# Loading x in two halves on two DMA queues in an eight-core decoder block

### What is the reference?

```python
def rmsnorm(x, g):
    return x * lax.rsqrt(jnp.mean(x * x, axis=-1, keepdims=True) + EPS) * g

h = rmsnorm(x, norm_mix_g)                       # x: 256 tokens x 1024 features
b_gate, c_gate, h_c, q, k, v = split(h @ w_in)   # six times 512 columns
y_conv = b_gate * causal_dwconv3(c_gate * h_c)
y_attn = attention(q, k, v)                      # 8 heads of 64, causal
x = x + concat(rmsnorm(y_conv), rmsnorm(y_attn)) @ w_out
# PEER: 8 heads, each picks 16 of 16384 experts for every token
qry = rmsnorm(x) @ w_query
s1, s2 = qry[first half] @ sub_keys1, qry[second half] @ sub_keys2
experts, g = the 16 best sums of the 16 best of s1 and the 16 best of s2, softmax of them
x = x + sum(g * gelu(expert_down[experts] . rmsnorm(x)) * expert_up[experts])
return rmsnorm(x, final_norm_g)
```

### What does the change do?

The 28 small columns move from the end of each row to its front. ScalarE's queue loads the small columns with the first four feature blocks (4208 bytes of a row), and SyncE's queue loads the other four (4096 bytes of a row) ahead of its first pair of weights. Blocks 4 to 7 are multiplied by their gains after a wait for the second load. ScalarE's wait stands ahead of block 5, VectorE's ahead of block 4. Everything else is as before; the later uses of x_T come after these.

```diff
@@ -19,6 +19,7 @@
 COLUMNS = 2 * KC + 3 * HC
+SPLIT_X = COLUMNS + KC // 2 * T
@@ -84,8 +85,8 @@
         x_cols = sb("x_cols", [P, KC * T + COLUMNS])
-        x_T = x_cols[:, 0:KC * T].rearrange("p (k t) -> p k t", t=T)
-        cols = x_cols[:, KC * T:KC * T + COLUMNS]
+        x_T = x_cols[:, COLUMNS:].rearrange("p (k t) -> p k t", t=T)
+        cols = x_cols[:, 0:COLUMNS]
@@ -287,6 +288,7 @@
+            sp.dma_start(x_cols[:, SPLIT_X:], all_T[:, SPLIT_X:]).then_inc(x_rest_loaded, 16)
             for n in range(0, UNITS, 2):
                 if loaded_by_act(n):
                     continue
@@ -353,13 +355,15 @@
         @block.scalar
         def _(act):
-            act.dma_start(x_cols[:, :], all_T).then_inc(x_loaded, 16)
+            act.dma_start(x_cols[:, 0:SPLIT_X], all_T[:, 0:SPLIT_X]).then_inc(x_loaded, 16)
             for n in range(0, RING, 2):
                 if loaded_by_act(n):
                     load_pair(act, n)
             act.preload_act_table(ACT.Sqrt)
             act.wait_ge(x_loaded, 16)
             for k in range(1, KC, 2):
+                if k == KC // 2 + 1:
+                    act.wait_ge(x_rest_loaded, 16)
                 act.activation(h_T[:, k, :], x_T[:, k, :], ACT.Copy, scale=g_mix[:, k:k + 1]).then_inc(h_by_act, 1)
@@ -492,6 +496,8 @@
             dve.wait_ge(x_loaded, 16)
             for k in range(0, KC, 2):
+                if k == KC // 2:
+                    dve.wait_ge(x_rest_loaded, 16)
                 dve.tensor_scalar(h_T[:, k, :], x_T[:, k, :], g_mix[:, k:k + 1], None, ALU.mult).then_inc(h_by_dve, 1)
@@ -942,7 +948,7 @@
     def feature_major(rows):
         features = rows.T.reshape(KC, P, len(rows)).transpose(1, 0, 2).reshape(P, -1)
-        return np.ascontiguousarray(np.concatenate([features, columns], axis=1))
+        return np.ascontiguousarray(np.concatenate([columns, features], axis=1))
```

More of the change, by code:

```diff
@@ L209, in block_kernel @@
         keys_loaded = [sem(f"keys_loaded{r}") for r in range(ROUNDS)]
-        x_loaded, gains_loaded, own_turned, own_ready, out_stored = map(
-            sem, ("x_loaded", "gains_loaded", "own_turned", "own_ready", "out_stored"))
+        x_loaded, x_rest_loaded, gains_loaded, own_turned, own_ready, out_stored = map(
+            sem, ("x_loaded", "x_rest_loaded", "gains_loaded", "own_turned", "own_ready", "out_stored"))
         unit_used, memsets_done, iota_ready, consts_ready, tri_ready = map(
```

### What did one profiled run look like?

One profiled execution on the slowest core, in us unless ns is written; L12 is line 12 of the kernel. 1 busy time (PEld: TensorE's weight loads), 2 busy tenths in 40 slices (PEclk: granted clock), 3 DMA queues, 4 the chain that ended last, 5 costly groups with the idle time before them and its releaser, 6 DMA issues.

```text
span 193.1 us, 2157 instructions; the slowest of 8 cores (190.4 to 193.1 us)
## 1 busy us (share of the span) xinstructions
PE 100.0 (52%) x844; PEld 52.9 (27%) x844; DVE 88.3 (46%) x215; ACT 39.4 (20%) x72; POOL 48.3 (25%) x43
## 2 busy tenths in 40 slices
PE   0049989999997655344227001674034430443852
PEld 0037977874443322112003000121001110111521
DVE  1027797200126500983340889884443535343451
ACT  0154927213232311041005012100000000000031
POOL 1000270400000000287330003533534434347000
PEclk9999999999999999975555555555555555555885
DMA  5999999999999999999999999999999999999940
GB/s 143 260 299 341 322 339 346 329 328 365 326 338 350 339 345 343 322 374 322 317 321 338 334 345 321 329 348 339 343 355 336 346 345 334 343 341 331 268 168 27
DMA packets 9090, 61.11 MB, mean 317 GB/s; under 512 B 1012, under 2 KB 1140, under 8 KB 2168
## 3 DMA queue, kind: packets, MB, share of 16 engines
q0 software_dynamic: 4896, 33.56, 51.2%
q1 hardware_dynamic: 3320, 21.12, 32.7%
q10 hardware_dynamic: 864, 6.31, 10.1%
HBM read 60.85 MB, written 0.13 MB: 316 GB/s over the span
## 4 chain that ended last, share of the span: by engine, by line
DMA 63%; PE 18%; POOL 7%; issue 5%; ACT 3%; DVE 2%; POOLq 1%; another core or an unknown queue 1%; ACTq 0%; DVEq 0%
DMA ring<-in_experts,expert 37%; DMA ring<-in_stream 20%; DMA ring<-in_experts,late_rows 5%; POOL ring L335 5%; PE psum L702 4%; PE psum L783 2%; PE psum L763 2%; PE psum L764 2%; PE psum L765 2%; POOL lo L272 1%; POOL ring L345 1%; ACT hi L370 1%; POOLq L76 1%; ACT squares_keys L379 1%; DVE ring L653 1%
## 5 line engine op out<-in xcount | busy, mean ns | idle before, releaser
L702 PE MATMUL psum<-ring,spread 128*32 128x256 f32 x256 | 30.2, 617 | 59.9 <-DVE spread L660 57.7
L335 POOL DMA_INDIRECT ring<-in_experts,expert x30 | 35.6, 1187 | 96.8 <-PE psum L702 55.7
L653 DVE SCALAR_TENSOR_TENSOR ring<-ring,x_wide 128x1024 f32<-128x1024 f32 x32 | 39.0, 1227 | 36.6 <-DMA ring<-in_experts,expert 35.2
L702 PEld LDWEIGHTS psum<-ring,spread 128*32 128x32 f32 x256 | 9.2, 153 | 79.8 <-DVE spread L660 73.2
L450 ACT ACTIVATE gelu<-dots,stats 128x2 f32<-128x2 f32 (+1 forms) x17 | 5.0, 295 | 79.6 <-DVE ring L653 79.6
L702 PE MATMUL psum<-ring,ffn_T 128*32 128x256 f32 x128 | 10.1, 432 | 11.5 <-DMA ring<-in_stream 11.0
L272 POOL TENSOR_TENSOR lo<-ring,hi 128x1024 fp32r<-128x1024 f32 x3 | 7.2, 2398 | 29.8 <-ACT hi L370 29.8
L717 PE MATMUL psum<-h_T,ring 128*128 128x256 f32 x16 | 5.5, 516 | 12.4 <-DVE h_T L495 12.4
L370 ACT ACTIVATE hi<-ring 128x1024 fp32r<-128x1024 f32 x7 | 7.3, 1053 | 4.4 <-DMA ring<-in_stream 2.5
L522 DVE TENSOR_REDUCE stats<-psum 128x2 f32<-128x512 f32 x1 | 0.7, 692 | 16.2 <-PE psum L804 16.2
L702 PEld LDWEIGHTS psum<-ring,ffn_T 128*32 128x32 f32 x128 | 3.5, 117 | 17.0 <-DMA ring<-in_stream 14.7
(11 more groups left out here) (163 smaller groups left out, 148.3 us busy)
## 6 DMA issues: line engine op xcount, KB each, us to landing
ring<-in_stream SPq DMA_DIRECT2D x18, 1024.0 KB, 21.3
ring<-in_stream ACTq DMA_DIRECT2D x5, 1024.0 KB, 32.0
x_cols<-in_all_T ACTq DMA_DIRECT2D x1, 1038.0 KB, 11.1
squares_keys<-in_keys SPq DMA_DIRECT2D x2, 512.0 KB, 14.1
ring<-in_stream SPq DMA_DIRECT2D x2, 512.0 KB, 19.9
ring<-in_experts,expert POOLq DMA_INDIRECT x30, 11.8
out_x<-x_att SPq DMA_DIRECT2D x1, 128.0 KB, 1.7
ring<-in_experts,late_rows POOLq DMA_INDIRECT x4, 11.4
```

Source lines behind the costliest of these rows:

```text
L335: pool.indirect_dma_start(ring[:, 2 * home(g):2 * home(g) + 2, :].rearrange("p a d -> p (a d)"), None, experts, bass.IndirectOffsetOnAxis( ...
L653: dve.scalar_tensor_tensor(down_of(g), down_of(g), 1.0, x_wide[:, :, :].rearrange("p c n -> p (c n)"), ALU.mult, ALU.mult, accum_out=dots[ ...
L702: done = pe.matmul(target[c * OWN:(c + 1) * OWN, :], left, rows[:, c * QUARTER:(c + 1) * QUARTER], start=start, stop=stop)
```

### How fast was the old version?

| what | value |
| --- | --- |
| time, median of 3 runs | 195.84 us (194.94 to 196.18) |
| the profiled execution, slowest core (2) | span 193.1 us |
| spans of the eight cores | 190.4 to 193.1 us |
| busy: PE, DVE, POOL, ACT | 100.0, 88.3, 48.3, 39.4 us |
| DMA | 61.11 MB, mean 317 GB/s |
| x_cols load | 1038.0 KB, median 11.1 us from issue to landing |
| a pair of the stream, SyncE's / ScalarE's queue | 1024.0 KB, 21.3 / 32.0 us from issue to landing |
| chain that ended last | DMA 63%, PE 18%, POOL 7%, issue 5%, ACT 3%, DVE 2% |

### What was expected?

The prediction took the DMA engines, full from about 3 us on with unchanged bytes, to bound the kernel. Its only credit was early DMA time: 195.84 - 0.5 = 195.3 us, range 194.2 to 196.5.

### What happened to the run time?

Run time went up by 0.7%.

| | before | after |
| --- | --- | --- |
| time, median of 6 runs each | 195.55 us (194.94 to 196.18) | 196.99 us (196.53 to 197.10) |
| ratio | | 1.007, 95% interval 1.0047 to 1.0093 |
| spans of the eight cores, profiled runs | 190.4 to 193.1 us | 190.9 to 194.7 us |
| TensorE starts, by core | 11.0 to 12.4 us | 13.7 to 15.9 us |
| last matmul of V ends, by core | 41.1 to 43.8 us | 45.3 to 48.4 us |

The change made the kernel 1.4 us slower in this measurement. Every ratio leaves out executions in a slower state of the chip (one die over 1% longer at a lower clock, or a time over 1.5% above the fastest of the same kernel): two of the kernel with a pause, and one of the kernel before.

The account below looks back on a forecast made before the run.

Parts of the forecast that it names:

- First weights at 13.7 us: Start of the kernel: 3.1 MB in at about 13.7 us, so the first weight pair lands then instead of at 12.4 us.
- 0 to 0.5 us ahead at the end of K: TensorE in K: begins 1.2 us later but loses its pauses, so it ends K 0 to 0.5 us ahead.
- The pauses before the units 1, 2 and 3: TensorE's idle times in K, 0.26, about 0.3 and 0.83 us, forecast to vanish because the splits are ready early.
- What happens at K only waits in the queue: After K: DMA is full and bytes do not change, so a head start only waits longer; little reaches the end.
- 0.5 us from the early DMA rate: DMA from 3 to 12 us: lacks 0.57 MB, worth 1.7 us; halving x rows, without 112-byte tails, credited 0.5 us.
- The strongest way to the other side: More, shorter packets lower the early rate; first matmul 1.2 us late frees ring units later, queued work slips: 197.1 us.

### Why was the prediction wrong, point by point?

The kernel took 196.99 us where 195.3 us (194.2 to 196.5) had been forecast. The forecast had one term, 0.5 us gained from the early DMA rate, and put what happens to TensorE at nothing. The term brought nothing, and TensorE's lateness cost 1.4 us.

**The main cause.** TensorE fell so far behind that SyncE's loads, which wait for it to free ring units, were issued too late and the DMA engines ran dry. In the first measurement V ended at 45.3 to 48.4 us instead of 41.1 to 43.8 us, by a later start and by a lower granted clock in all eight cores: 0.81 from 24 to 26 us on until 31 to 34 us, then about 3 us at 0.50 (mean of 20 to 50 us: 0.84 to 0.86, where the same kernel in two later sessions had 0.94 to 1.00). The five cores that ended V at 46.1 us or later moved 182 to 304 GB/s from 46 to 52 us, against at least 335 GB/s before, and spanned 193.1 to 194.7 us; the other three spanned 190.9 to 191.3 us. In core 7 the loads behind the pair that waits for the first two units of Q went out from 50.0 us on instead of 42.7 us. At 60 us the cores had moved 18.5 MB on average where it had been 19.0 MB, at 155 us 50.4 where it had been 51.0 MB, so nearly the whole deficit was there by 60 us. That lateness makes the hole and the time was shown by nine extra matmuls in the changed kernel, in a session without the level 0.81: the kernel took 1.0148 times the time of before. V ended at 47.1 to 47.5 us in four cores, which moved 173 to 262 GB/s from 46 to 52 us and spanned 194.2 to 195.3 us. They were the four that also ran about 3 us at 0.50; the four at full clock ended V by 46.2 us, moved at least 310 GB/s and spanned 191.2 to 193.1 us. When the expert keys (1 MB) were loaded early as well, the rate in that stretch stayed at 339 GB/s or more, but a hole opened at 80 to 90 us and the ratio was 1.0139: this puts the cost on the late TensorE, and the hole is where it shows.

**What share is the change's.** The split brings the late start, about 3 us, but without the level 0.81 that hides: the changed kernel itself measured 0.999 (0.9968 to 1.0011) and 0.9989 (0.9968 to 1.001) of the kernel before in two later sessions, and the kernel before with TensorE held back to 14.4 to 16.3 us measured 1.0018 (0.9989 to 1.0046). What the first measurement had besides was the lower clock, and with it the slack was exceeded. It was lower in all six executions of the changed kernel there (mean of the eight cores over the span 0.708 to 0.717, against 0.719 to 0.730 in its 22 later ones). That the clock made the whole difference between 1.007 and 0.999 is inferred, since no run changed the clock alone. One set of runs supports it: the changed kernel with a pause of TensorE in K took 199.9 us in the five executions in which pairs of neighbouring cores had a mean clock of 0.70 or less, and 197.2 us in the other three, beside 197.4 us for the kernel before. Why the clock was lower is not settled. The level of 0.81 did not show in the trace of the kernel before with TensorE's pauses filled, nor in those of the changed kernel later; in the trace with the pause it came in two of eight cores. The Trainium skill (TensorE: Matmul & The Clock Gate, Seeing it yourself) tells of a peak-current limit that takes a whole die to 13/16 once three of its cores run dense matmuls. The level of 0.81 agrees with 13/16; the rest agrees only in part, since with the pause two cores of a die had 0.81 beside two at 1.00, and in the later sessions the changed kernel ran matmuls without a break from 20 to 50 us in all eight cores and the level did not come.

**First weights at 13.7 us.** This step failed. They landed at 15.5 us in core 2 (13.7 to 15.9 us over the cores). The forecast took x and the two first pairs to be in when the DMA engines had moved just their bytes, 3.1 MB; x, forecast complete near 6 us by the same reckoning, let h_T begin only at 8.8 us. But transfers of one queue overlap with those behind them: before, x and the first pair, 2.1 MB, were complete only when 2.6 MB had been moved (up to 12 us). With the same surplus of 0.5 MB the forecast for the first weights would have been about 15 us, an estimate. The Trainium skill (DMA: Bandwidth & Descriptors, Queues, rings and completion order) says that each DMA engine takes turns between the queues it has work for, packet by packet. The trace agrees: the two halves of x took 8.0 and 7.9 us, and the first pairs of both queues landed together.

**0 to 0.5 us ahead at the end of K.** Wrong in sign. The pauses before the units 1, 2 and 3 were lost as forecast (TensorE was busy all 10 us from 20 to 30 us, against 9.05 us), but they are worth 1.4 us and the start came 3.2 us later. In core 2 the work behind K began at 29.9 us instead of 28.5 us.

**What happens at K only waits in the queue.** This is the main step that failed. It is right for small shifts, as the later runs of the changed kernel show (V ended by 45.8 us), and wrong as a general rule. The DMA engines were full before because 20 units of ring kept them so; that slack was used up where V ended later than about 46 us, and this step put it as if it had no end. A full DMA row says that there is slack, not how much.

**0.5 us from the early DMA rate.** Nothing of it came. Up to 12 us the core moved 2.62 MB against 2.63 MB, and the count of packets under 512 bytes over the run rose from 1012 to 1028, so the short pieces did not vanish.

**The strongest way to the other side** named 197.1 us, by a lower early rate and a slip of the ring units. The slip was the right mechanism; the early rate was not. That its time came so near to the measured 196.99 us is in part luck: it counted on a start 1.2 us late and no change of clock, and a start 3 us late by itself did not bring it about.

### What carries over to other kernels?

When loads are gated by what an engine frees, work out the slack (bytes issued less bytes moved at the moment when the next load is released) before calling a delay hidden. A load that is split over two queues delays what stands behind it in both: the small first operand came 3 us earlier and the large one, which TensorE also needs, 3 us later. Sending later bytes ahead filled one hole and opened another at the next handover; as long as the engine stayed late, only 0.1% came back. And repeat a difference under 1% in another session before it is believed.

### What did the runs show of the hardware?

The granted clock of TensorE has a third value in these rows beside 1.00 and 0.50: 0.81, in all eight cores of the kernel after from 24 to 26 us on until 31 to 34 us and again from 43 to 49 us on, and in two cores alone, 4 and 5, from about 40 to past 85 us with a pause added. Apart from it, a stretch of about 3 us at 0.50 came between 30 and 39 us while TensorE had work without a break, in some cores and not in others: in four of the kernel before, in all eight of the kernel after, and in three and in four cores of the same program in the two later sessions. The kernel after ran without 0.81 in its two later traces, and the same kernel before took 194.31 to 197.41 us from session to session, more than the change did in any of them.
